# Partition sums of nine accumulators: block transposes on VectorE and one product in place of eight TensorE transposes

## The edit

VectorE transposes a finished accumulator in 32x32 blocks and adds up each row of each block: that gives 128 x 32 numbers, in which each of the four quadrants of 32 partitions holds the sums over its own partitions. One product with a constant matrix (ones where row and column agree modulo 32) adds the four quadrants. ScalarE copies the result to the parameters in four pieces, one for each quadrant. The two accumulators of a stage become one accumulator and one tile for the transposed blocks; PSUM bank 6 and the waits that kept it free are no longer used.

```diff
+            c[:, K_FOLD:K_FOLD + P] = i % SUB == j % SUB
...
             def x_back(k):
-                if k == 2:
-                    pe.wait_ge(sem("mod_added"), 1)
...
             def mods(name, k, pl):
-                if g in X_BANK_FREE:
-                    pe.wait_ge(x_ready, X_BANK_FREE[g])
-                for j in range(8):
-                    mm = pe.transpose(PS[:, mod_bank(g, j), j % 4 * P:j % 4 * P + P], ADAC[SUM_AT[g]][:, j * P:j * P + P], ID)
-                mm.then_inc(sem("mod_sum"), 1)
+                pe.matmul(PS[:, 7, 0:P // SUB * KD], FOLD[:], QSUM[:], start=True, stop=True).then_inc(sem("mod_sum"), 1)
...
             def late_mods(g):
-                    pe.wait_ge(sem("pt_ready"), turned_by(63))
-                for j in range(8):
-                    mm = pe.transpose(PS[:, mod_bank(g, j), j % 4 * P:j % 4 * P + P], ADAC2[g % 2][:, j * P:j * P + P], ID)
-                mm.then_inc(sem("mod_sum"), 1)
+                pe.matmul(PS[:, 7, 0:P // SUB * KD], FOLD[:], QSUM[:], start=True, stop=True).then_inc(sem("mod_sum"), 1)
...
             def mod_add(g, pl):
-                for j in range(8):
-                    p = PS[:, mod_bank(g, j), j % 4 * P:j % 4 * P + P]
-                    e = act.activation(p, p, ACT.Copy, accum_out=m)
+                for q in range(P // SUB):
+                    r = slice(SUB * q, SUB * q + SUB)
+                    e = copy(m, PS[r, 7, q:P // SUB * KD:P // SUB])
...
+            def quadrant_sums(turned):
+                return dve.tensor_reduce(QSUM[:], turned[:].rearrange("p (b j) -> p b j", j=SUB), AX, ALU.add)
...
             def late_ada(n, b):
-                        if g - 2 >= N_FIRST:
-                            dve.wait_ge(sem("mod_sum"), g - 1)
                         ins = ts(acc[:], ADAW2[:, b % 2, :], col(SILC), None, ALU.mult)
+                    if kt == 7:
+                        chained(ins)
+                        chained(dve.transpose(ADAT2[:], acc[:]))
+                        dve.wait_ge(sem("mod_sum"), g)
+                        ins = quadrant_sums(ADAT2)
                     ins.then_inc(sem("ada_used"), 1)
...
             def ada(pl, n, a):
-                        if before:
-                            pl.at_least(dve, sem("mod_sum"), before[-1] + 1, 2)
+                    if kt == 7:
+                        chained(ins)
+                        chained(dve.transpose(ADAT[:], acc[:]))
+                        if g:
+                            pl.at_least(dve, sem("mod_sum"), g, 1)
+                        ins = quadrant_sums(ADAT)
                     ins.then_inc(sem("ada_used"), 1)
```

More of the change, by code:

```diff
@@ L59 @@
 K_ALL = K_INV + 1
+K_FOLD = K_ALL
 def constants():
-    c = np.zeros((P, K_ALL), np.float32)
+    c = np.zeros((P, K_ALL + P), np.float32)
     r = np.arange(P)
@@ L206, in two_blocks @@
         ADAW = phase("ada_w", 66, [4, D])
-        ADAC = [phase("ada_sum0", 82.5, [D]), phase("ada_sum1", 86.5, [D])]
+        ADAC, ADAT = phase("ada_sum", 82.5, [D]), phase("ada_sum_blocks_T", 86.5, [D])
         ADAW2 = phase("late_ada_w", 48.25, [2, D])
-        ADAC2 = [phase("late_ada_sum0", 64.25, [D]), phase("late_ada_sum1", 68.25, [D])]
+        ADAC2, ADAT2 = phase("late_ada_sum", 64.25, [D]), phase("late_ada_sum_blocks_T", 68.25, [D])
+        QSUM = phase("quadrant_sums", 101.125, [P // SUB * KD])
         ROW = nc.alloc_sbuf_tensor_at("rows", [P, 4, T], F32, offset=DENSE)
@@ L247, in two_blocks @@
         OO, XX = phase("delta_o", 80, [DH, P]), phase("delta_x", 84, [DH, P])
-        GROW = phase("decay_sum_rows", 101.25, [P])
+        GROW = phase("decay_sum_rows", 101.125, [P])
+        FOLD = phase("fold_quadrants", 101.625, [P])
         LG = phase("decay_terms", 84, [DH, NT, P])
@@ L527, in two_blocks @@
         MOD_AT = {("v1", 4): 0, ("v1", 7): 1, ("conv1", 7): 2, ("nsa1", 5): 4, ("last", 0): 5}
-        SUM_AT = [1, 0, 1, 1, 0, 1]
-        X_BANK_FREE = {1: 6}
         LATE_ADA = [0, 0, 1, 1, 1, 2, 1, 1, 1, 1, 1, 1, 1, 1, 1, 2, 1, 1, 1, 1, 1, 1, 1, 1]
@@ L544, in half_tok @@
             return slice(256 * half, 256 * half + 256)
-        def mod_bank(g, j):
-            return 7 if j >= 4 else 6
         def first_bank(p, k):
@@ L636, in _ @@
             sp.dma_start(CST[:, K_CM:K_ALL], cst[:, K_CM:K_ALL]).then_inc(sem("biases_loaded"), 16)
+            sp.dma_start(FOLD[:], cst[:, K_FOLD:K_FOLD + P]).then_inc(sem("biases_loaded"), 16)
             def load_compress(k):
@@ L946, in later_rows_turned @@
             def later_rows_turned():
-                pe.wait_ge(sem("biases_loaded"), 16 * 17)
+                pe.wait_ge(sem("biases_loaded"), 16 * 18)
                 for tile, rows, to in ((1, N2, 128), (2, N3, 256), (3, 64, 384)):
@@ L1984, in mod_add @@
                 pl.at_least(act, sem("mod_sum"), g + 1, 1)
-                for j in range(8):
-                    m = PAR[:, MOD + 8 * g + j:MOD + 8 * g + j + 1] if pl.iters == 1 else PAR[:, ds(pl.i * 8 + (MOD + 8 * g + j), 1)]
-                    p = PS[:, mod_bank(g, j), j % 4 * P:j % 4 * P + P]
-                    e = act.activation(p, p, ACT.Copy, accum_out=m)
+                for q in range(P // SUB):
+                    r = slice(SUB * q, SUB * q + SUB)
+                    m = PAR[r, MOD + 8 * g:MOD + 8 * g + 8] if pl.iters == 1 else PAR[r, ds(pl.i * 8 + (MOD + 8 * g), 8)]
+                    e = copy(m, PS[r, 7, q:P // SUB * KD:P // SUB])
                 e.then_inc(sem("mod_added"), 1)
@@ L2010, in _ @@
             tiles_ready(act, pl, 0)
-            act.wait_ge(sem("biases_loaded"), 16 * 17)
+            act.wait_ge(sem("biases_loaded"), 16 * 18)
             tile_used(act.activation(SMR[:], PS[:, pl.bank(0), :], ACT.Identity, bias=col(SMB)), pl, 0)
@@ L2511, in late_ada @@
                     g, kt = N_FIRST + b // 8, b % 8
-                    acc = ADAC2[g % 2]
+                    acc = ADAC2
                     if kt:
@@ L2526, in ada @@
                     g, kt = a // 8, a % 8
-                    acc = ADAC[SUM_AT[g]]
+                    acc = ADAC
                     if kt == 0:
-                        before = [q for q in range(g) if SUM_AT[q] == SUM_AT[g]]
-                        if before:
-                            pl.at_least(dve, sem("mod_sum"), before[-1] + 1, 2)
                         ins = ts(acc[:], ADAW[:, a % 4, :], col(SILC), None, ALU.mult)
@@ L2600, in body @@
                         dve.sem_inc(bank_free[pl.bank(k)], 1)
-                stage(name, 8 * 3, body)
+                stage(name, 8 * 3 + 2, body)
             def unit_lo(pl, name, per, k, dst, src, hi):
```

## The program it belongs to

```python
mod = (jax.nn.silu(c) @ ada_w[l] + ada_b[l]).reshape(B, N_SUBLAYERS, 3, D_MODEL)
shift, scale, gate = mod[:, :, 0], mod[:, :, 1], mod[:, :, 2]

h = modulate(rms_norm(x, norm_g[l, 0]), shift[:, 0], scale[:, 0])
x = x + 0.5 * gate[:, 0, None, :] * swiglu(h, ffn1_w_in[l], ffn1_w_out[l])
...
```

## The kernel as it stood

| | before |
|---|---|
| time, median of 3 runs | 1886.01 us (1884.2 to 1886.02) |
| profiled execution | 1886.92 us, its span 1885.3 us |
| TensorE products | 1864.9 us, 99% of the span |
| VectorE | 1017.1 us, 54% |
| ScalarE | 758.7 us, 40% |
| chain of work that ended last | TensorE 95%, VectorE 3%, ScalarE 1% |
| longest waits of TensorE for another engine | 8.4 us once at the start, 2.8 us in two, 1.1 us, 0.8 us |

### Its profile

The page is one execution under the profiler, slowest core; times in us unless marked ns, Lnnn a source line. Parts: engine busy times, 40 slices in busy tenths (PEclk is TensorE's granted clock), DMA queues, the critical chain, the costliest instruction groups (busy, mean ns, idle before and its releaser), DMA issues.

```text
span 1885.3 us, 25774 instructions
## 1 busy us (share of the span) xinstructions
PE 1864.9 (99%) x9438; PEld 1550.6 (82%) x9438; DVE 1017.1 (54%) x1468; ACT 758.7 (40%) x1456; POOL 230.2 (12%) x286
## 2 busy tenths in 40 slices
PE   8999999999999999999999999999999999999998
PEld 6888878777888888888889788888888888888887
DVE  6687566765576753333336866456433763333332
ACT  5445534565333532223225753335323342222332
POOL 1111041000010400000011346153000100000010
PEclk9999999999999999999999999999999999999999
DMA  8866523211476333333333333212334333333331
GB/s 315 281 183 207 181 61 107 68 37 50 134 249 191 91 90 99 100 90 103 103 86 123 114 100 86 74 38 68 96 100 145 100 91 99 93 97 97 104 93 53
DMA packets 334361, 216.59 MB, mean 115 GB/s; under 512 B 24237, under 2 KB 318330, under 8 KB 333630
## 3 DMA queue, kind: packets, MB, share of 16 engines
q1 hardware_dynamic: 322150, 170.93, 31.4%
q0 software_dynamic: 11504, 40.79, 6.4%
q10 hardware_dynamic: 616, 3.67, 0.5%
HBM read 206.54 MB, written 7.89 MB: 114 GB/s over the span
## 4 chain that ended last, share of the span: by engine, by line
PE 95%; DVE 3%; ACT 1%; issue 1%; DMA 0%; DVEq 0%; SPq 0%; ACTq 0%
PE psum L436 27%; PE psum L438 27%; PE psum L437 26%; PE psum L1663 2%; DVE delta_qkv_T L2493 1%; PE psum L1465 1%; PE psum L1495 1%; PE psum L1356 1%; PE psum L1372 1%; PE psum L1476 1%; DVE w_lo L395 1%; PE psum L1556 1%; PE psum L1200 1%; PE psum L1199 1%; PE psum L1198 1%
## 5 line engine op out<-in xcount | busy, mean ns | idle before, releaser
L436 PE MATMUL psum<-act_hi,w_hi 128*128 128x512 f32 (+1 forms) x1632 | 651.3, 399 | 1.3 <-DVE act_lo L2493 0.8
L438 PE MATMUL psum<-act_hi,w_lo 128*128 128x512 f32 (+1 forms) x1632 | 634.1, 389 | 0.0
L437 PE MATMUL psum<-act_lo,w_hi 128*128 128x512 f32 (+1 forms) x1632 | 633.5, 388 | 0.0
L395 DVE TENSOR_TENSOR w_lo<-w_raw,w_hi 128x1024 fp32r<-128x1024 f32 x304 | 389.1, 1283 | 313.3 <-ACT w_hi L387 291.5
L387 ACT ACTIVATE w_hi<-w_raw 128x1024 fp32r<-128x1024 f32 x304 | 317.7, 1052 | 174.9 <-PE psum L438 166.5
L436 PEld LDWEIGHTS psum<-act_hi,w_hi 128*128 128x128 f32 x1632 | 307.3, 188 | 65.5 <-issue 4.5
L438 PEld LDWEIGHTS psum<-act_hi,w_lo 128*128 128x128 f32 x1632 | 307.1, 188 | 64.5
L437 PEld LDWEIGHTS psum<-act_lo,w_hi 128*128 128x128 f32 x1632 | 307.5, 188 | 60.2 <-issue 1.4
L436 PE MATMUL psum<-ffn_hi,w_hi 128*128 128x512 f32 (+1 forms) x396 | 145.8, 368 | 0.0
L438 PE MATMUL psum<-ffn_hi,w_lo 128*128 128x512 f32 (+1 forms) x396 | 144.8, 366 | 0.0
L437 PE MATMUL psum<-ffn_lo,w_hi 128*128 128x512 f32 (+1 forms) x396 | 144.8, 366 | 0.0
(11 more groups left out here) (408 smaller groups left out, 2354.0 us busy)
## 6 DMA issues: line engine op xcount, KB each, us to landing
w_raw<-in_ffn_w_in SPq DMA_DIRECT2D x88, 512.0 KB, 3.7
w_raw<-in_w_in SPq DMA_DIRECT2D x68, 512.0 KB, 3.8
w_raw<-in_mix_w_in SPq DMA_DIRECT2D x52, 512.0 KB, 3.7
ada_w<-in_ada_w POOLq DMA_DIRECT2D x48, 512.0 KB, 5.1
w_raw<-in_ffn_w_out SPq DMA_DIRECT2D x32, 512.0 KB, 3.7
late_ada_w<-in_ada_w POOLq DMA_DIRECT2D x24, 512.0 KB, 4.9
w_raw<-in_ffn_w_out SPq DMA_DIRECT2D x16, 384.0 KB, 3.2
w_raw<-in_w_branch_a SPq DMA_DIRECT2D x8, 512.0 KB, 4.5
```

The costliest lines, as they stand in the source:

```text
L395: dve.tensor_tensor(WLO[:, n % 4, :], RAW[:, n % 4, :], WHI[:, n % 4, :].bitcast(F32), ALU.subtract).then_inc(w_lo, 1)
L436: pe.matmul(out, whi, hhi, start=start, stop=False)
L437: pe.matmul(out, whi, hlo, start=False, stop=False)
L438: return pe.matmul(out, wlo, hhi, start=False, stop=stop)
```

## On the chip

About level: a run takes 0.26% more time than it did.

The changed kernel takes 1891.72 us (median of 7 executions, 1886.53 to 1894.3) against 1886.01 us before (7 executions, 1884.2 to 1887.49): a ratio of 1.0026, 95% interval 1.0017 to 1.0036. It is slower by about 5 us. The first trace after is of the fastest of the seven, 1886.53 us with a span of 1884.8 us, so it shows the new waits but not the whole loss; its mean granted clock of TensorE is 0.999, that of the six others 0.996 to 0.998.

What follows compares the result with a forecast made beforehand. The prediction took TensorE to bound the kernel in every stage touched, busy 99% of the span. 5.4 us saved less 4.3 us of new waits gave about 1 us faster, 1885.0 us, range 1881.0 to 1888.5.

Steps and rivals of the forecast that it cites:

- a saving of 5.4 us: TensorE, nine groups: eight transposes (0.80 us) give way to one product allowed 0.2 us, 0.6 us saved per group.
- 4.3 us of new waits: TensorE waiting for VectorE behind the last products of groups 0, 1 and 8: about 0.4, 1.9 and 2.0 us.
- no later wait would absorb either part: TensorE after the change: no later wait takes up any of the 5.4 us saved or 4.3 us of waits.
- The saving, 0.6 us for each of nine groups: TensorE, each group: transposes of 0.80 us out, one product with full weight load in at 0.2 us; 5.4 us altogether.
- VectorE's addition, 2.5 us: VectorE behind a group's eighth product: transposing 1024 elements and reducing them, 2.5 us for both with their chaining.
- Group 0 waits 0.4 us: TensorE after group 0: it comes 2.26 us after the last product, so waits about 0.4 us with the semaphore.
- group 1 waits 1.9 us: TensorE after group 1: it comes 0.70 us after the last product, so waits about 1.9 us.
- counted as hidden: Groups 2 to 7: VectorE is far ahead, so its added 2.5 us costs TensorE no wait.
- Group 8 waits 2.0 us: Next stage's first tile: merged_lo from VectorE has slack 0.48 us, so TensorE waits about 2.0 us.
- The way to the other side, 1889.5 us by passes of 2 us each: VectorE's block transpose and reduction take 2 us each, adding 1.5 us to each of three waits; time near 1889.5 us.

## Afterwards

### Why the prediction was wrong

The prediction was 1885.0 us, no change that can be seen, from a saving of 5.4 us less 4.3 us of new waits. The kernel got slower, to 1891.72 us.

The main cause of the slower kernel: VectorE's transposing and reducing, 2.5 us for a group, stands in VectorE's order ahead of work that TensorE needs at once, at group 1 in the stage v1 and at group 8 at the end of the stage merge1. With both taken out of the way, and all work kept, the kernel took 1886.9 us where the changed kernel, measured beside it, took 1893.2 us: 6.3 us less.

Waits of this kind the prediction had: 4.3 us forecast, 4.7 and 5.2 us measured at groups 1 and 8 in two executions. What failed is the step that no later wait would absorb either part: a wait in a later stage, two smaller waits and the clock stand in its sum at nothing. In an execution of 1892.5 us these took 6.8 us.

Point by point:

- *The saving, 0.6 us for each of nine groups.* Right: the one product that takes the place of the transposes (the fold) holds TensorE 0.14 us where it does not wait, the eight transposes held it 0.80 us. 0.65 us for a group, 5.9 us in all.
- *VectorE's addition, 2.5 us.* Right: 1.25 and 1.22 us. It was allowed for from a pass over the same tile that took 1.28 us.
- *Group 0 waits 0.4 us, group 1 waits 1.9 us.* Group 0 did not wait, as VectorE ended its last sum 1.7 us earlier than before and TensorE came only 1.2 us earlier; group 1 waited 1.7 us. Group 3, counted as hidden, lost 0.8 us: from the product ahead of its fold to the fourth behind it 1.92 us passed, at other folds 1.15 us, at the eight transposes 1.80 us.
- *Group 8 waits 2.0 us.* Too small: 3.0 and 3.5 us in two executions. The slack was read from the trace of before, with both engines in their old places. But TensorE came to the next stage, out1, 2.9 us earlier in the execution of 1886.5 us, part of it through the savings of the groups ahead, while VectorE's last sum hung on the load of its `ada_w` tile and began only 1.8 us earlier. What TensorE had won beyond that it lost here.
- *"TensorE meets no later wait that would absorb either part."* This step failed. Behind the change TensorE waits 1.8 to 2.0 us for the load of delta_inv, a matrix of a later stage, which it did not before. The shorter TensorE program moved a fetch of its own code into the four stores from which the way to delta_inv starts; one issue of a store took 1.5 to 2.1 us instead of 0.6, and the chain behind it, which ended just in time before, ended late. The kernel before with nothing but its code moved, so that a fetch fell into these stores, got the same slow issue (2.2 us) and the same wait (2.1 us).
- *What is not in the sum at all: the clock.* In an execution of the changed kernel that took 1892.5 us the granted clock of TensorE fell to 0.50 within 1.5 us behind the wait of 3.5 us at out1, and again behind the wait for delta_inv, for 3.4 us each; the products of 512 columns went at 0.43 us instead of 0.23. That costs 1.7 us each time. In the fastest execution (1886.5 us) neither wait was followed by it. The Trainium skill, page "TensorE: Matmul & The Clock Gate", section "What's actually happening", says that the clock is halved or let through whole according to how busy TensorE has lately been. The traces here agree in that their granted clock has only these two levels, 0.50 and 1.00.
- *The way to the other side, 1889.5 us by passes of 2 us each.* Its time came nearer to the measured one than the forecast, but by luck: the passes took 1.25 and 1.22 us.

With these numbers the sum comes out for the execution of 1892.5 us. Saved: 5.9 us. Lost: 1.7 (group 1), 0.8 (group 3), 0.6 (a wait for w_lo), 3.5 (group 8), 2.0 (delta_inv) and twice 1.7 us (half clock), 12.0 us. The difference is 6.1 us; in the traces the way from first to last product grew from 1870.9 to 1877.4 us, 6.5 us. It also comes out for the execution of 1886.5 us. Saved: 5.9 us, and 1.7 us for a stretch at half clock near 645 us that the trace of the kernel before has and this one has not. Lost: 1.7, 0.8, 0.5 (w_lo), 3.0 and 1.8 us, 7.8 us; the difference is 0.2 us, and the way from first to last product grew by 0.4 us.

How often half clock follows such a wait is known from the traced executions of these kernels alone: behind the waits of 2.9 to 3.5 us at out1 in two of three, behind those of 1.8 to 2.1 us for delta_inv in one of five. Of the other executions the mean granted clock is known: 0.9963 on average in nine of the changed kernel, 0.9981 in 21 of the kernel before measured beside them. Over 1890 us that difference is worth some 3.4 us (an estimate), as much as the two stretches above. With both sums out of the way it is 0.9978. There the waits leave about 2 us of the saving, yet the median, 1886.9 us, is 1.2 us above that of the kernel before; why is open.

### What to carry to other kernels

Work moved from a bound engine to an idle one is paid for at the places where the idle engine is the last to deliver: look for them in its order of work, and take the slack there less whatever the bound engine will have gained by then, since a partner that hangs on a load does not move up with it. A new wait of the matmul engine may be followed by a stretch at half clock, so that its price is not its length alone. Where a change alters the number of instructions, compare the places of code fetches (the queue "instruction" among the DMA queues) in both traces before explaining a new wait in a stage that was not touched.

### What was not expected of the hardware

- A fetch of 16 KB of TensorE's code held up the issue of a store by SyncE for 0.9 to 1.6 us; in the hole only some 10 GB/s moved, where the stores beside it moved about 200.
- Semaphore increments on TensorE are not free: with 80 of them at its start the first product began at 15.3 us, with 176 at 29.9 us, so 96 more took 14.6 us, about 0.15 us each.
- Half clock began 1.5 us after a wait of 3.55 us had ended, with the products already back at full pace; 0.9 us after a wait of 2.9 us in another execution; and not at all after one of 3.0 us in a third.
